# Time mixing: the triangular inverse works on the half of the columns that a level changes

### What is the reference?

```python
def wkv7_scan(r, decay, k, v, kk, a, s0):
    def step(S, inp):
        r_t, w_t, k_t, v_t, kk_t, a_t = inp
        sa = jnp.einsum('bhij,bhj->bhi', S, -kk_t)
        S = (S * w_t[:, :, None, :] + sa[..., None] * (kk_t * a_t)[:, :, None, :]
             + v_t[..., None] * k_t[:, :, None, :])
        return S, jnp.einsum('bhij,bhj->bhi', S, r_t)
```

### Which lines change?

Each level changes only half of the columns of the inverse and of its transpose (with blocks of j = 2^level columns, every second block). After the change the three products of levels 1 to 4 have a moving operand of 32 columns instead of 64, read with a stride (blocks of j columns, 2j apart); the stationary operand still has 64 columns. The mask writes only those columns of Ym, which has a buffer of its own for each level, whose other columns are set to the identity once at the start (four VectorE copies of 128x512). The copies write only the changed columns, into the inverse (`Xn`) and the transpose (`XT`) in place, in one ScalarE copy of 128x256 for both. To find room, the loads of the output projection's `b` and of its first rows `res` move from the middle of time mixing to the start of the output projection.

```diff
--- before.py
+++ after.py
@@ -590,9 +590,13 @@
         bT, kT = sb("bT", [P, AW]), sb("kT", [P, AW])
         AM = sb("AM", [P, SLOTS, UNITS, 4, CHUNK])
         ZB, RB, ZK, RK_ = range(4)
-        X = sb("X", [P, SLOTS, UNITS, CHUNK])
-        TX = sb("TX", [P, NCH, 2, HP, CHUNK])
-        Ym = sb("Ym", [P, UNITS, CHUNK])
+        L = LEVELS - 1
+        ONE = UNITS * CHUNK
+        XX = sb("X", [P, GW + 2 * SLOTS * ONE + CHUNK])
+        of_units = lambda ap: ap.rearrange("p (u n) -> p u n", u=UNITS)
+        Xn = of_units(XX[:, 0:ONE])
+        XT = [of_units(XX[:, ONE * (1 + b):ONE * (2 + b)]) for b in range(SLOTS)]
+        Ym = sb("Ym", [P, L, UNITS, CHUNK])
         decay_at = sb("decay_at", [P, 4])
         rhs, U = sb("rhs", [P, GW]), sb("U", [P, GW])
         S = sb("S", [P, 4, GW])
@@ -602,7 +606,7 @@
         bank = [psum[:, i, :] for i in range(8)]
         PREP, S_BANK, U_BANK, R_BANK = 2, 3, 5, 6
         s = Sems(nc, ctx, "em",
-                 "cst mu half loaded0 loaded1 loaded2 first first_out raw state_in lora_T lora wa_mm w_in a_in tanh decay_at decay_in kk sqk ss rs kp "
+                 "cst mu half ym_eye loaded0 loaded1 loaded2 first first_out raw state_in lora_T lora wa_mm w_in a_in tanh decay_at decay_in kk sqk ss rs kp "
                  "cum cprev exps pprev pend_mm pend z_nat b_nat k_nat r_nat rk bonus z_T b_T k_T r_T z_out b_out k_out r_out a_mm "
                  "zb_in masked eye_in x1 y_mm ym tx_mm tx_new zk_mm rhs_mm rhs u_mm u s_mm s_new out_mm y_out "
                  "centred ysq var rstd ynorm gated stored0 stored1 pool dve", kept)
@@ -617,11 +621,25 @@
         LOADS = 3
         CSTS = 2 * 7 + 1 + 2
         FIRST_ROWS = SHIFT_W // P
-        L = LEVELS - 1
         e_rows = [slice(HD * e, HD * e + HD) for e in range(2)]
         HB = CHUNK // 2
         low_rows, high_rows = [[slice(HD * e + o, HD * e + o + HB) for e in range(2)] for o in (0, HB)]
         group = [slice(HP * g, HP * g + HP) for g in range(2)]
+        HALVES = HP * CHUNK // 2
+
+        def side(ap, lv, h):
+
+            return ap.rearrange("p (k h j) -> p k h j", h=2, j=1 << lv)[:, :, h, :]
+
+        def side_of_units(ap, lv, h):
+
+            return ap.rearrange("p u (k h j) -> p u k h j", h=2, j=1 << lv)[:, :, :, h, :]
+
+        def both_new(t, lv, g):
+
+            apart = ONE * (1 + t % SLOTS) + (1 << lv)
+            pair = XX[:, GW * g:GW * g + 2 * apart].rearrange("p (x n) -> p x n", x=2)[:, :, 0:GW]
+            return pair.rearrange("p x (k h j) -> p x k h j", h=2, j=1 << lv)[:, :, :, 0, :]
         by_chunk = lambda ap: ap.rearrange("p (c n) -> p c n", c=NCH)
         by_unit = lambda ap: ap.rearrange("p (u n) -> p u n", u=UNITS)
         by_side = lambda ap: ap.rearrange("p (q e v) -> p q e v", q=2, e=2)
@@ -937,17 +955,21 @@
                 dve.wait_ge(s["eye_in"], 2 * t + g + 1)
                 if t:
                     dve.wait_ge(s["tx_mm"], tx_count(t - 1, L, g))
-                v.tensor_tensor(TX[:, g, 1, :, :], a, each(c_first, HP), ALU.mult).then_inc(s["x1"], 1)
+                v.tensor_tensor(XT[t % SLOTS][:, group[g], :], a, each(c_first, HP), ALU.mult).then_inc(s["x1"], 1)
 
             def level(t, lv):
                 for g in range(2):
                     dve.wait_ge(s["y_mm"], level_count(t, lv, g))
+                    out, got = Ym[:, lv - 1, group[g], :], bank[g][:, 0:HALVES]
                     if lv == L:
-                        v.tensor_copy(Ym[:, group[g], 0:HB], bank[g][:, 0:HP * HB].rearrange("p (q n) -> p q n", q=HP)).then_inc(s["ym"], 1)
+                        v.tensor_copy(out[:, :, 0:HB], got.rearrange("p (q n) -> p q n", q=HP)).then_inc(s["ym"], 1)
                         continue
-                    v.tensor_tensor(Ym[:, group[g], :], bank[g][:, 0:GW].rearrange("p (q n) -> p q n", q=HP),
-                                    each(c_off[lv - 1], HP), ALU.mult).then_inc(s["ym"], 1)
-
+                    v.tensor_tensor(side_of_units(out, lv, 0), got.rearrange("p (q k j) -> p q k j", q=HP, j=1 << lv),
+                                    side(c_off[lv - 1], lv, 0).unsqueeze(1).broadcast_to([P, HP, CHUNK // (2 << lv), 1 << lv]),
+                                    ALU.mult).then_inc(s["ym"], 1)
+
+            for lv in range(1, L):
+                v.tensor_copy(Ym[:, lv - 1], each(c_off[lv - 1], UNITS)).then_inc(s["ym_eye"], 1)
             decay_offsets()
             prep_kk(0)
             prep_w(0)
@@ -1021,16 +1043,12 @@
                 for g in range(2):
                     act.wait_ge(s["tx_mm"], tx_count(t, lv, g))
                     if lv == 0:
-                        m = a.copy(flat(TX[:, g, 0, :, :]), bank[g][:, 0:GW])
-                    elif lv < L - 1:
-                        m = a.copy(TX[:, g].rearrange("p x u n -> p (x u n)"), bank[g])
-                    elif lv == L - 1:
-
-                        a.copy(flat(TX[:, g, 0]), bank[g][:, 0:GW])
-                        m = a.copy(flat(X[:, t % SLOTS, group[g], :]), bank[g][:, GW:])
+                        m = a.copy(flat(Xn[:, group[g], :]), bank[g][:, 0:GW])
+                    elif lv < L:
+                        m = a.copy(both_new(t, lv, g), bank[g][:, 0:GW].rearrange("p (x k j) -> p x k j", x=2, j=1 << lv))
                     else:
                         for r_ in low_rows:
-                            m = a.copy(X[r_, t % SLOTS, group[g], HB:], bank[g][r_, GW:GW + HP * HB].rearrange("p (q n) -> p q n", q=HP))
+                            m = a.copy(XT[t % SLOTS][r_, group[g], HB:], bank[g][r_, 0:HALVES].rearrange("p (q n) -> p q n", q=HP))
                     m.then_inc(s["tx_new"], 1)
 
             def of_chunk(lo):
@@ -1160,7 +1178,7 @@
                 if t:
                     pe.wait_ge(s["tx_new"], tx_count(t - 1, L, g))
                 for q, e, r_, col in each_head():
-                    m = mm(bank[g][r_, col], TX[r_, g, 1, q, :], c_eye[r_, :], start=True, stop=True)
+                    m = mm(bank[g][r_, col], XT[t % SLOTS][r_, HP * g + q, :], c_eye[r_, :], start=True, stop=True)
                 m.then_inc(s["tx_mm"], 1)
 
             def level_y(t, lv):
@@ -1170,27 +1188,31 @@
                         for q in range(HP):
                             for e in range(2):
                                 m = mm(bank[g][high_rows[e], HB * q:HB * (q + 1)], AM[low_rows[e], t % SLOTS, HP * g + q, ZB, HB:],
-                                       TX[low_rows[e], g, 0, q, 0:HB], start=True, stop=True)
+                                       Xn[low_rows[e], HP * g + q, 0:HB], start=True, stop=True)
                         m.then_inc(s["y_mm"], 1)
                         continue
-                    for q, e, r_, col in each_head():
-                        m = mm(bank[g][r_, col], AM[r_, t % SLOTS, HP * g + q, ZB, :], TX[r_, g, 0, q, :], start=True, stop=True)
+                    for q, e, r_, _ in each_head():
+                        m = mm(bank[g][r_, HB * q:HB * (q + 1)], AM[r_, t % SLOTS, HP * g + q, ZB, :],
+                               side(Xn[r_, HP * g + q, :], lv, 0), start=True, stop=True)
                     m.then_inc(s["y_mm"], 1)
 
             def level_tx(t, lv):
                 for g in range(2):
                     pe.wait_ge(s["ym"], level_count(t, lv, g))
+                    old = XT[t % SLOTS]
                     if lv == L:
                         for q in range(HP):
                             for e in range(2):
-                                m = mm(bank[g][low_rows[e], GW + HB * q:GW + HB * (q + 1)], Ym[high_rows[e], HP * g + q, 0:HB],
-                                       X[high_rows[e], t % SLOTS, HP * g + q, HB:], start=True, stop=True)
+                                m = mm(bank[g][low_rows[e], HB * q:HB * (q + 1)], Ym[high_rows[e], lv - 1, HP * g + q, 0:HB],
+                                       old[high_rows[e], HP * g + q, HB:], start=True, stop=True)
                         m.then_inc(s["tx_mm"], 1)
                         continue
-                    for q, e, r_, col in each_head():
-                        mm(bank[g][r_, col], TX[r_, g, 1, q, :], Ym[r_, HP * g + q, :], start=True, stop=True)
                     for q, e, r_, _ in each_head():
-                        m = mm(bank[g][r_, GW + HD * q:GW + HD * (q + 1)], Ym[r_, HP * g + q, :], TX[r_, g, 1, q, :], start=True, stop=True)
+                        mm(bank[g][r_, HB * q:HB * (q + 1)], old[r_, HP * g + q, :],
+                           side(Ym[r_, lv - 1, HP * g + q, :], lv, 0), start=True, stop=True)
+                    for q, e, r_, _ in each_head():
+                        m = mm(bank[g][r_, HALVES + HB * q:HALVES + HB * (q + 1)], Ym[r_, lv - 1, HP * g + q, :],
+                               side(old[r_, HP * g + q, :], lv, 1), start=True, stop=True)
                     m.then_inc(s["tx_mm"], 1)
 
             def rec(t, c, stage):
@@ -1233,7 +1255,7 @@
 
                             pe.wait_ge(s["masked"], 4 * (t + 2))
```

(35 more changed lines are left out.)

### What did one profiled run look like?

The page is one execution under the profiler, slowest core; times in us unless marked ns, Lnnn a source line. Parts: engine busy times, 40 slices in busy tenths (PEclk is TensorE's granted clock), DMA queues, the critical chain, the costliest instruction groups (busy, mean ns, idle before and its releaser), DMA issues. The chain is left out here.

```text
span 2041.7 us, 49399 instructions; the slowest of 8 cores (2026.5 to 2041.7 us)
## 1 busy us (share of the span) xinstructions
PE 1739.7 (85%) x21905; PEld 1540.1 (75%) x21905; DVE 851.7 (42%) x1662; ACT 424.6 (21%) x1010; POOL 709.2 (35%) x396
## 2 busy tenths in 40 slices
PE   5799999999999937989988999479979999968345
PEld 5799999999999926878877888468857777746221
DVE  4200122222234126777766777486560000035134
ACT  2200000000021113444544444221120000035010
POOL 3022220221143014445545544378534566300111
PEclk9899999999999968999999999789989999979577
DMA  7622334444321064243355420157222333255412
GB/s 163 143 78 76 98 113 150 139 133 142 120 72 51 23 134 80 36 80 64 59 141 141 81 47 14 24 171 248 74 84 109 127 125 122 95 144 166 156 48 79
DMA packets 126980, 211.85 MB, mean 104 GB/s; under 512 B 16485, under 2 KB 78024, under 8 KB 126402
## 3 DMA queue, kind: packets, MB, share of 16 engines
q1 hardware_dynamic: 110018, 147.37, 24.1%
q0 software_dynamic: 16064, 50.41, 10.1%
q10 hardware_dynamic: 688, 10.93, 2.0%
HBM read 145.41 MB, written 75.81 MB: 108 GB/s over the span
## 5 line engine op out<-in xcount | busy, mean ns | idle before, releaser
L206 PE MATMUL ei_ps<-ei_w_high,x_high 128*128 128x336 f32 (+11 forms) x1528 | 479.8, 314 | 34.0 <-DVE x_low L257 21.9
L206 PE MATMUL ei_ps<-ei_w_high,x_low 128*128 128x336 f32 (+11 forms) x1528 | 479.5, 314 | 0.0
L206 PE MATMUL ei_ps<-ei_w_low,x_high 128*128 128x336 f32 (+11 forms) x1528 | 479.2, 314 | 0.0
L206 PEld LDWEIGHTS ei_ps<-ei_w_high,x_high 128*128 128x128 f32 (+2 forms) x1528 | 280.9, 184 | 37.2 <-DVE x_low L257 23.0
L206 PEld LDWEIGHTS ei_ps<-ei_w_low,x_high 128*128 128x128 f32 (+2 forms) x1528 | 281.0, 184 | 2.3
L206 PEld LDWEIGHTS ei_ps<-ei_w_high,x_low 128*128 128x128 f32 (+2 forms) x1528 | 280.7, 184 | 2.2
L186 POOL TENSOR_TENSOR ei_w_high<-ei_w,ei_one 128x2720 fp32r<-128x2720 f32 (+4 forms) x12 | 53.9, 4491 | 492.0 <-PE ei_ps L206 482.8
L411 PE MATMUL oi_ps<-oi_w_high,x_high 128*128 128x512 f32 (+1 forms) x352 | 143.5, 408 | 14.1 <-POOL oi_w_low L382 6.2
L411 PE MATMUL oi_ps<-oi_w_low,x_high 128*128 128x512 f32 (+1 forms) x352 | 141.1, 401 | 0.0
L411 PE MATMUL oi_ps<-oi_w_high,x_low 128*128 128x512 f32 (+1 forms) x352 | 141.1, 401 | 0.0
L280 DVE TENSOR_TENSOR ei_stage<-ei_ps,ei_mu 128x336 f32<-128x336 f32 (+5 forms) x85 | 42.8, 504 | 222.7 <-PE ei_ps L206 222.7
(11 more groups left out here) (289 smaller groups left out, 3285.1 us busy)
## 6 DMA issues: line engine op xcount, KB each, us to landing
oi_w<-in_odd_w_in POOLq DMA_DIRECT2D x8, 2048.0 KB, 9.0
em_rkv<-s_p SPq DMA_DIRECT2D x32, 384.0 KB, 5.3
em_rkv<-s_p_before POOLq DMA_DIRECT2D x32, 384.0 KB, 6.5
s_p<-oi_stage SPq DMA_DIRECT2D x42, 256.0 KB
s_p<-ei_stage SPq DMA_DIRECT2D x60, 168.0 KB
s_p_before<-ei_stage SPq DMA_DIRECT2D x60, 168.0 KB
ei_x_in<-in_xT SPq DMA_DIRECT2D x15, 512.0 KB, 7.2
out_kv_sample<-in_cache ACTq DMA_DIRECT2D x15, 512.0 KB, 4.4
```

The source lines that it names most:

```text
L206: mm = nc.tensor.matmul(ps[n % NB][0:rows, 0:cw], x[:, k, lo:lo + rows], w[:, k, :], start=(k == 0 and i == 0), stop=(k == KD - 1 and i == 2))
```

### How long did it take before?

| what | value |
|---|---|
| time, median of 3 runs | 2075.48 us (2047.79 to 2094.46) |
| the profiled execution's own time, and span of its slowest core | 2043.44 us, 2041.7 us |
| spans of the 8 cores | 2026.5 to 2041.7 us |
| granted clock, mean, dies 0 and 1 | 0.938, 0.936 |
| time mixing's levels | the first starts at 784.4 us, the last ends at about 1294 us |
| stretch 900 to 1000 us | PE busy 92.58, DVE 78.76, ACT 45.16, POOL 49.97 us, granted clock 1.00 |
| idle of PE before the line 1191 matmuls, all tiles | 10.1 us |
| a VectorE mask of 128x384 out of PSUM (line 929) | 549 ns |

### What did the forecast say?

TensorE was taken as the limit of time mixing, its weight loads limiting the narrowed products. Gains of 7 to 13 and 5 to 8 us, less small costs, were summed to about 14 us saved: 2055 us, range 2008 to 2084.

### What happened to the run time?

New time over old: 1.0064, so slower.

The changed kernel is slower by 0.64%: the ratio of its time to that of the kernel before is 1.0064, 95% interval 1.0044 to 1.0084, which is 13 us (9 to 17) of about 2045. The medians of 14 runs are 2062.99 and 2048.25 us. A few runs of either kernel are slower, with one die or both at a lower clock; the ratio leaves them out.

The account below looks back on a forecast made before the run.

Parts of the forecast that it names:

- forecast of a small gain: Whole kernel: 8 to 20 us less, about 14; chance of a time within 2% put at 0.69.
- the list of costs: Time mixing: products 7 to 13 us and shorter waits 5 to 8 us gained; identity copies 3, moved loads 0 to 2 lost.
- The slower side: TensorE's strided reads cost more than halved columns save; 2 ns a record gives 13 us; over 2% slower, chance 0.07.
- the pitch of the products: Levels 1 to 4, 3 x 2176 records: weight loads become the limit, 1 to 2 ns a record less, 7 to 13 us.
- the term for them and the masks: Between levels: mask 420 to about 290 ns, copies 586 to about 373; shorter waits and chain give 5 to 8 us.
- Small terms: Costs set against the gain: four identity copies about 3 us at the start, moved loads 0 to 2 us.

### Why the forecast of a small gain was wrong

**The main cause.** TensorE loses its full clock more often and for longer. The forecast had 8 to 20 us less; the change made it 13 us more (ratio 1.0064, 1.0044 to 1.0084). With the three products of a level given back their 64 moving columns, and all else left as changed, the kernel took 0.9988 of the time before; with one of the three given back, 1.0008. The mean time at half clock in time mixing was 11.1 us before, 15.2 with all three wide, 29.3 with one wide and 54.8 with none. From all three wide to none it rises by 39.6 us and the stretch of time mixing grows by 12.8 us, about 0.3 us for each (at most a half could be lost). On the eight cores together the clock fell 18 times before the change, for 4.4 us in the mean, and 43 times after it, for 10.2 us. Tiles that ran at full clock throughout were 0.2 us shorter after the change, place by place, so the loss lies in the tiles with a fall.

**How the clock is lost.** TensorE's granted clock goes between 1.2 and 2.4 GHz (0.50 and 1.00 in the rows). Time mixing has pauses of TensorE of 0.9 to 2.0 us in both kernels, most of them without a releaser in the records (28 before, 51 after; the others wait for VectorE or ScalarE). With 64 moving columns the clock was under 0.95 soon after 2 of 49 of them; with 32 columns after 25 of 57. Why a pause brings the clock down more often with 32 columns, the runs don't show; nor do these pauses account for all the falls, 43 after the change. One such fall, after a pause of 1.70 us, lasted some 20 us, in which TensorE was busy throughout and started a record every 53 ns instead of every 29. The Trainium skill (TensorE: Matmul & The Clock Gate, Part 1: The HAM clock gate) has a clock of two levels that activity releases. The stretches of 5 us that lie wholly after the fall or after the return show 0.50 and 1.00, which agrees.

**Failed step: the list of costs had no clock.** The sum took its durations from rows at a granted clock of 1.00 and held them to be valid after the change. The slower side was seen in strided reads alone. Those were not it: with neighbouring columns read instead (which gives a wrong inverse), the pitch was 29 ns too and the time still 1.0047 of before. In place of the missing term, time mixing had 54.8 us at half clock after the change and 11.1 before, in the mean of the cores, and the kernel lost 13 us.

**Size missed: the pitch of the products.** The step was that the weight loads, with 64 stationary columns unchanged, become the limit at once, so that a record goes from 29 ns to 27 or 28, worth 7 to 13 us. The kind was right and the size was zero: 16 records took 0.46 to 0.47 us after as before, 29 ns each. In the same trace records with a 32x32 stationary operand and the same 32 moving columns come every 19 ns, so the moving columns don't set the 29 ns; the size of the stationary operand goes with it. Records with a 64x64 stationary operand that use all four pairings of input and output half come every 15 to 16 ns, so the limit is one of each pairing, some 58 ns a record. Whether it is the load itself or the hand-over between load and product wasn't taken apart. The Trainium skill (TensorE: Matmul & The Clock Gate, LDWEIGHTS) lets a load's time go with its columns alone and not with its rows; its formula gives, as an estimate, 26.7 ns for 32 columns. The difference between the loads here, 135 ns with 64x64 and 108 with 32x32, is 27 ns and agrees, but rows and columns shrink together there, so no row here parts them.

**Right that the copies are not the limit, but the term for them and the masks was too large.** The mask went from 420 to about 290 ns, as forecast, and the copy of the two products from 586 to 377 (373 was forecast). The step then took 5 to 8 us for shorter waits and a shorter chain. Half masks, half copies and moved loads together (the kernel with all products wide) came to 0.9988 (0.9966 to 1.0010) of before, the moved loads alone to 0.9982 (0.9963 to 1.0002): no gain from the copies and masks that a time shows. The step read all 10.1 us of TensorE's idle time before the second product of a level as waits for the mask; only 4.0 us were, 4.9 had no releaser, and the waits for the mask fell to 2.5 us. The stretch is 2.5 us shorter with the half copies and masks than with the moved loads alone, which one profiled execution of each can't make sure.

**Small terms.** The copies of the identity took about 1.3 us in all, between 753.3 and 754.6, where 3 us were put down. The moved loads cost nothing, where 0 to 2 us were. The terms as written add up to 7 to 18 us of gain, not 8 to 20.

**Luck in the absolute time.** 2055 us was forecast and 2063 measured, which looks close. But 2055 is 14 us under a base of some 2069 us, and the base was too high: the median before is 2048.25 us. The two errors, the base and the sign of the change, partly cancelled.

### What carries over to other kernels?

Before narrowing a moving operand, look at what sets the pitch: if the records start no faster with half the columns, there is nothing to gain on TensorE, and here taking the columns away cost it its clock. Where a stage has short pauses that the clock now survives, forecast the clock as well as the durations, and read the granted clock and the number of instructions of a stretch beside its busy time, since a slow clock looks like a busy engine. And when a change takes work from several engines at once, try each engine's part alone: here the part on VectorE and ScalarE was harmless and the part on TensorE was the loss.

### What did the hardware show that was not expected?

- A pause of 0.9 to 2.0 us, which left the clock at 0.95 or more in 47 of 49 cases with 64 moving columns, was followed by a fall in 25 of 57 with 32, and falls lasted 10.2 us in the mean in place of 4.4, although the time that TensorE was busy in time mixing rose slightly (470.7 to 475.7 us of 520 in the slowest cores).
- Halving the moving columns of a 64x64 product left its pitch at 29 ns a record, and its median duration at 218 to 219 ns.
- Moving operands in blocks of 2 to 16 columns, read with a stride, had the same pitch as neighbouring columns: 0.47 us for 16 records in both.
- Records with a 64x64 stationary operand come every 29 ns on two pairings of input and output half and every 15 to 16 ns on four.
- Left open: why narrower moving operands bring more falls and longer ones; what makes the pauses, since for most of them the records name no releaser, and how much each of the two later products of a level adds to the loss, since they were widened only together.
